# Two halves of a low-part split moved from VectorE to GpSimd in a two-layer decoder trunk

**Profiler page.** One profiled execution on the slowest core, in us unless ns is written; L12 is line 12 of the kernel. 1 busy time (PEld: TensorE's weight loads), 2 busy tenths in 40 slices (PEclk: granted clock), 3 DMA queues, 4 the chain that ended last, 5 costly groups with the idle time before them and its releaser, 6 DMA issues.

```text
span 740.6 us, 8857 instructions
## 1 busy us (share of the span) xinstructions
PE 693.7 (94%) x3404; PEld 398.5 (54%) x3404; DVE 280.6 (38%) x516; ACT 174.5 (24%) x309; POOL 18.3 (2%) x30
## 2 busy tenths in 40 slices
PE   6999999899999999997999999999999999998883
PEld 5888778633543543332488878776343453442331
DVE  2439984701231121221552798662121321221225
ACT  3216432311311311110230534342121122101101
POOL 4000000100000000000020000000000000000001
PEclk9999999799999999999999999977999999999997
DMA  9974039969999999999984330993999998999981
GB/s 335 348 244 153 1 156 422 365 274 412 410 408 397 388 420 420 423 419 421 397 270 168 114 115 29 400 421 141 425 403 421 416 423 350 423 421 423 419 362 58
DMA packets 45736, 240.94 MB, mean 325 GB/s; under 512 B 3424, under 2 KB 3616, under 8 KB 20992
## 3 DMA queue, kind: packets, MB, share of 16 engines
q1 hardware_dynamic: 44512, 238.21, 79.9%
q0 software_dynamic: 1040, 2.04, 1.1%
q10 hardware_dynamic: 144, 0.13, 0.1%
HBM read 239.32 MB, written 1.05 MB: 325 GB/s over the span
## 4 chain that ended last, share of the span: by engine, by line
PE 72%; DMA 14%; DVE 11%; ACT 2%; issue 1%; DVEq 0%; SPq 0%; ACTq 0%
PE psum L956 24%; DMA up_w<-in_w_up 13%; PE psum L699 13%; PE psum L987 11%; PE psum L914 5%; PE psum L719 4%; PE psum L726 4%; PE psum L939 3%; DVE piece_lo L1053 2%; PE psum L679 1%; DVE scores L1090 1%; PE psum L867 1%; PE psum L968 1%; ACT xT L625 1%; DMA x<-in_x 1%
## 5 line engine op out<-in xcount | busy, mean ns | idle before, releaser
L956 PE MATMUL psum<-up_w,xT 128*64 128x512 f32 x512 | 113.8, 594 | 9.1 <-DMA up_w<-in_w_up 9.1
L987 PE MATMUL psum<-down_w,scores 128*64 128x512 f32 x512 | 113.4, 595 | 0.6 <-ACT scores L634 0.6
L699 PE MATMUL psum<-piece_hi,hT_part 128*128 128x512 f32 x288 | 90.6, 396 | 0.7 <-DVE piece_lo L1053 0.7
L956 PEld LDWEIGHTS psum<-up_w,xT 128*64 128x64 f32 x512 | 37.1, 137 | 82.3 <-issue 66.2
L1370 DVE TENSOR_TENSOR y_lo<-psum,y_hi 128x512 fp32r<-128x512 f32 x32 | 22.1, 691 | 134.5 <-ACT y_hi L641 134.5
L987 PEld LDWEIGHTS psum<-down_w,scores 128*64 128x64 f32 x512 | 36.6, 137 | 64.6 <-issue 62.4
L956 PE MATMUL psum<-gate_a,xT 128*64 128x512 f32 x256 | 56.9, 594 | 4.6 <-DMA gate_a<-in_w_gate 4.6
L699 PEld LDWEIGHTS psum<-piece_hi,hT_part 128*128 128x128 f32 x288 | 53.0, 188 | 12.3 <-DVE piece_lo L1053 1.5
L956 PE MATMUL psum<-gate_b,xT 128*64 128x512 f32 x256 | 56.4, 593 | 0.0
L699 PE MATMUL psum<-piece_lo,hT_part 128*128 128x512 f32 x144 | 56.2, 390 | 0.0
L1355 DVE SCALAR_TENSOR_TENSOR work<-work,psum 128x512 f32<-128x512 f32 x16 | 11.0, 688 | 117.5 <-ACT work L632 117.5
(11 more groups left out here) (221 smaller groups left out, 832.6 us busy)
## 6 DMA issues: line engine op xcount, KB each, us to landing
up_w<-in_w_up SPq DMA_DIRECT2D x32, 2048.0 KB, 13.1
down_w<-in_w_down SPq DMA_DIRECT2D x64, 1024.0 KB, 12.0
gate_b<-in_w_gate SPq DMA_DIRECT2D x32, 1024.0 KB, 13.0
gate_a<-in_w_gate SPq DMA_DIRECT2D x32, 1024.0 KB, 16.2
up_w<-in_w_in SPq DMA_DIRECT2D x6, 2048.0 KB, 11.1
down_w<-in_w_in SPq DMA_DIRECT2D x4, 2048.0 KB, 20.8
down_w<-in_w_out SPq DMA_DIRECT2D x4, 2048.0 KB, 8.1
up_w<-in_w_in SPq DMA_DIRECT2D x4, 1024.0 KB, 8.3
```

The lines of the kernel that those rows point to most:

```text
L699: ins = pe.matmul(o, src[a][:, c, t * P:(t + 1) * P], w[b][:, c, :], start=(c == 0 and n == 0), stop=(c == DC - 1 and n == len(parts) - 1))
L956: ins = pe.matmul(psum[e * SLOTS:(e + 1) * SLOTS, bank, :], xT[:, c, k:k + SLOTS], w[:, e, c, :], start=(c == 0), stop=(c == DC - 1))
L987: ins = pe.matmul(psum[e * SLOTS:(e + 1) * SLOTS, 2 + n, :], heT[:, c, e * SLOTS:(e + 1) * SLOTS], down_w[:, e, c, n * COLS:(n + 1) * COLS ...
```

**Timings so far.**

- median of 3 runs: 742.49 us (741.86 to 742.87)
- profiled execution: 742.43 us, its span 740.6 us
- mean granted TensorE clock: 0.975 of full speed
- busy: PE, DVE, ACT, POOL: 693.7, 280.6, 174.5, 18.3 us
- low-part subtractions on DVE: 20 in all, 2281 to 2293 ns each
- chain that ended last: PE 72%, DMA 14%, DVE 11%, ACT 2%

**Task.**

```python
# D_MODEL = 1024, SEQ = 256, DEPTH = 2, float32
def hybrid_layer(x, ...):
    h = rms_norm(x, norm1)
    z = h @ w_in                      # za | bq | bk | bv | cq | ck | cv | cg
    a_out = causal_spatial_gating(jax.nn.gelu(za), a_ln_g, a_ln_b, a_ws, a_bs)
    b_out = dilated_attention(heads(bq, 8), heads(bk, 8), heads(bv, 8))
    ro = retention(rotary(heads(cq, 4), pos), rotary(heads(ck, 4), pos), heads(cv, 4))
    c_out = jax.nn.silu(cg) * (group_norm(ro) * ret_gn)
    x = x + jnp.concatenate([a_out, b_out, c_out], axis=-1) @ w_out
    return x + hier_moe(rms_norm(x, norm2), ...)   # top group, then top 2 of its experts
# two layers, then a final rms_norm
```

**Change tried.** For CVG and BV the subtraction of the second half (chunks 4 to 7) is done by GpSimd, with the same operands and the same operation, in the order CVG, BV, behind its scaling of the router's weights. Each waits only for ScalarE's high part of that half. The halves on VectorE are counted by one semaphore, those on GpSimd by another, and TensorE waits for the one that belongs to the half.

```diff
--- before.py
+++ after.py
@@ -270,7 +270,7 @@
         turn_copied_a, turn_copied_d = signal("turn_copied_a", 6), signal("turn_copied_d", 6)
 
         hT_hi_ready, hT_split = signal("hT_hi_ready", 5), signal("hT_split", 1)
-        piece_hi_ready, piece_split = signal("piece_hi_ready", 10), signal("piece_split", 10)
+        piece_hi_ready, piece_split, piece_split_pool = signal("piece_hi_ready", 10), signal("piece_split", 8), signal("piece_split_pool", 2)
         projected = signal("projected", 6)
         proj_copied_a, proj_copied_d = signal("proj_copied_a", 6), signal("proj_copied_d", 5)
         scored, masked, exped = signal("scored", 2), signal("masked", 2), signal("exped", 2)
@@ -338,6 +338,16 @@
 
         HI_AFTER = {CVG: ZA + 1, BV: CQK + 1, 6: CVG + 1, 7: BV + 1}
 
+        POOL_PARTS = {(CVG, 1): 1, (BV, 1): 2}
+        DVE_PARTS = {part: k + 1 for k, part in enumerate((j, b) for j in SPLIT for b in range(2) if (j, b) not in POOL_PARTS)}
+
+        def part_split(eng, l, j, b):
+
+            if (j, b) in POOL_PARTS:
+                eng.wait_ge(piece_split_pool.sem, piece_split_pool.at(l, POOL_PARTS[j, b]))
+            else:
+                eng.wait_ge(piece_split.sem, piece_split.at(l, DVE_PARTS[j, b]))
+
         def piece_arrived(eng, l, j):
             eng.wait_ge(piece_loaded[j].sem, piece_loaded[j].at(l, 16))
 
@@ -479,6 +489,12 @@
 
                 pool.wait_ge(route_params_loaded.sem, route_params_loaded.at(l, route_params_loaded.turn))
                 pool.tensor_tensor(rw[:], rw[:], gain2[:].unsqueeze(2).to_broadcast([P, DC, ROUTE]), ALU.mult).then_inc(rw_scaled.sem, 1)
+
+                for j in (CVG, BV):
+                    half = slice(None), slice(4, 8)
+                    pool.wait_ge(piece_hi_ready.sem, piece_hi_ready.at(l, 2 * SPLIT[j] + 2))
+                    pool.tensor_tensor(piece_lo[j][half], piece[j][half], piece_hi[HI_BUFFER[j]][half].bitcast(F32),
+                                       ALU.subtract).then_inc(piece_split_pool.sem, 1)
 
                 if l == DEPTH - 1:
                     break
@@ -693,7 +709,7 @@
                             between()
                         if wait and (c % 4 == 0 or c == chunks[0]):
 
-                            pe.wait_ge(piece_split.sem, piece_split.at(l, 2 * SPLIT[j] + c // 4 + 1))
+                            part_split(pe, l, j, c // 4)
                         for n, (a, b) in enumerate(parts):
                             src = mix_a if j > BV and c < 2 else hT_parts
                             ins = pe.matmul(o, src[a][:, c, t * P:(t + 1) * P], w[b][:, c, :], start=(c == 0 and n == 0),
@@ -1185,7 +1201,6 @@
                 split_lo(CVG, 0)
                 copy_piece(CQK, qkc[:, 2:4, :].rearrange("p c t -> p (c t)"))
                 copy_probs(0)
-                split_lo(CVG, 1)
 
                 dve.wait_ge(spatial_done.sem, spatial_done.at(l, 1))
                 w0 = work0[:, 0:T * A_W].rearrange("p (t g d) -> p t g d", t=T, g=4)
@@ -1209,7 +1224,6 @@
                 mask(1)
                 mixed_lo(mix_a[0][:], mix_a[1][:], 7, 2)
                 copy_piece(CVG, vgc[:, 1, :], rstd_in[:, 1:2])
-                split_lo(BV, 1)
                 norm_probs(1)
 
                 dve.wait_ge(inner_ready.sem, inner_ready.at(l, 1))
```

**Outcome.** Slower: a run takes 1.3% more time than it did.

| | before | changed |
|---|---|---|
| median | 742.17 us (740.97 to 742.87) | 750.86 us (749.6 to 751.64) |
| ratio | | 1.0126, 95% interval 1.0108 to 1.0144 |
| profiled execution, its span | 742.43, 740.6 us | 750.26, 748.4 us |
| busy: PE, DVE, ACT, POOL | 693.7, 280.6, 174.5, 18.3 us | 692.1, 280.9, 174.5, 39.9 us |

The kernel became 1.26% slower. VectorE gave away four subtractions of 2.28 us, 9.1 us of work, and its busy time did not fall: 280.9 us after 280.6. The timeline of the changed kernel in the first layer, in the columns of the earlier trace rows to which these lines answer, shows why: VectorE's division took far longer, and the time for which an instruction is held counts as busy.

A forecast was written before the change was run, and what follows sets the result against it. TensorE was taken to set the pace where the change acts, with VectorE nearly level. About 4 us net lost per layer, 8 us in two, gave 742.5 + 8 = 750.5 us, range 743 to 755.

The forecast's parts named there:

- VectorE's division is held by GpSimd: At the softmax division: GpSimd's subtraction and VectorE instructions reading two SBUF tiles exclude each other, as with a two-element instruction (2.21 us).
- GpSimd needs 4.7 us: Each moved subtraction: about 4.7 us on GpSimd, estimated as twice its 2.33 us for 128x1024, against 2.29 us on VectorE.
- Who comes first was left open: At the softmax division: GpSimd first stops TensorE for 4.5 us; VectorE first makes GpSimd end 1.5 us after TensorE's need.
- the 2 to 3 us more: If VectorE is first, the BV half behind CVG's holds up the gating and the rotary step by 2 to 3 us more.
- A layer loses about 4 us net: In each of two layers, whichever engine comes first at the division, the kernel loses about 4 us net, 8 us together.
- The gain of 1.1 us from the old waits: TensorE's waits for CVG's second low half (0.33 us) and the decays (about 0.2 us) vanish in each layer, 1.1 us in all.
- The expert stage does not give it back: After the changed pieces: expert loads start behind them, so the 8 us lost in two layers is not regained.
- the branch where VectorE is first: VectorE keeps its turn until its own subtraction ends at 68.75 us; GpSimd ends near 73.4, 1.5 us after TensorE's need.

**Why the change made the kernel slower, and how the prediction stood.**

**The cause.** A GpSimd operation with two SBUF inputs and a VectorE operation that reads two tiles of SBUF (the memory in which the pieces and the scores lie) don't run at the same time. ScalarE completes the high part of the piece with the retention group's value and gate (CVG) just as VectorE is about to divide the softmax's scores by their sums. GpSimd started its 4.51 us subtraction 0.05 us ahead of that division, whose 1.83 us became 6.14; TensorE, which needs the divided scores at once, stood still for 4.1 us in each of the two layers, 8.2 us in all. With that half alone on GpSimd the kernel took 751.58 us, no less than with both. With GpSimd told to wait for the division it took 742.74 us against 741.26 before. And a GpSimd operation of no use, put at that moment into the kernel before, with all low parts left on VectorE, made it 750.38 us: the meeting costs the time, not the hand-over of the work. That operation read one tile twice and held the division all the same. A GpSimd operation with a single input was not tried.

**The forecast was right in its direction, its mechanism and its size**: 750.5 us with 743 to 755, measured 750.86. That the size agrees so closely is partly luck, since two terms that the prediction lacked partly cancel in the profiled executions: 3.7 us lost to a lower clock, 2.4 us regained in the second layer's routing. Point by point:

- *VectorE's division is held by GpSimd, as a two-element VectorE instruction was at the end of the program (2.21 us, ending with GpSimd's operation).* Right for the division. The Trainium skill, "SBUF — State Buffer", section "Who interferes with whom", says that VectorE instructions with two SBUF inputs contend with GpSimd instructions that read SBUF, and that one with at most one SBUF input, outside the modes that use both port pairs, does not. The traces agree with both: 5.005 us for the held first part of the division, and 1.23 us, its usual time, for the rotary product that reads one SBUF and one PSUM tile while GpSimd was at work. The two-element instruction from which the prediction reasoned reads a single SBUF tile and was held all the same, so it was no example of the case that it stood for; no run tried why it was held.
- *GpSimd needs 4.7 us.* Measured 4.51 us, and 3.60 us where both inputs were the same tile.
- *Who comes first was left open, at about 4 us a layer either way.* GpSimd did, in both layers, by 0.05 to 0.07 us. With GpSimd first the divided scores had been forecast at 71.2 us and came at 70.7; TensorE's standstill of 4.5 us was 4.1. With VectorE first, GpSimd's half was to come 1.5 us after TensorE's need. Where GpSimd was made to start behind the division, TensorE waited 1.36 us for it. That was with the half of the attention's value piece (BV) left on VectorE, so the 2 to 3 us more that the prediction put on BV behind it were not tried.
- *A layer loses about 4 us net.* Too low, and the missing term is TensorE's clock. It stood at 0.50 of full speed (1.2 of 2.4 GHz) from 72 to 75 us in the first layer and from 434 to 440 us in the second, where the kernel before has 1.00. From the transposes of the probabilities to the rotary swap matmuls, which follow the first half of CVG's product, TensorE needed 9.37 us instead of 8.07 (8.40 less the old wait of 0.33) in the first layer and 10.45 instead of 8.09 in the second, 3.7 us in all. That this is the clock's doing shows in the kernel with the useless GpSimd operation: in its second layer TensorE waited 3.2 us, the clock stayed at 1.00, and the stretch took 8.45 us as before.
- *The gain of 1.1 us from the old waits.* It was there and was drowned: the waits of 0.33 us for the half are gone, and between the swap matmuls and the first attention output TensorE gained 0.35 us in each layer. The sum to the second layer's attention output is 8.2 + 3.7 - 0.7 - 0.7 = 10.5 us, less the 0.2 us given back between the layers (next point), 10.3 us. The two traces stand 10.5 us apart there (463.65 and 474.13 us).
- *The expert stage does not give it back.* Right for the first layer: its first expert load is issued 4.7 us later (107.59 instead of 102.86), the kernel is 4.72 us behind where its routing begins, and 4.5 us when the second layer starts. Not so in the second layer. In its routing the profiled execution of before ran at 0.50 for 12 us and that of the changed kernel at 0.81 for 9, and the distance fell from 10.5 to 8.1 us. Whether that follows from the shift or differs from execution to execution was not tried; the medians stand 8.7 us apart.
- *The half of BV was feared only in the branch where VectorE is first.* In the changed kernel it cost next to nothing, since it became ready only after the gating product was done. Alone on GpSimd it made the kernel 748.23 us: it began 0.04 us ahead of the gating product, which went from 0.69 to 5.08 us, and TensorE waited 2.9 us in each layer for the work behind it.

**What to carry to other kernels.**

Before VectorE's work is moved to GpSimd, look at which VectorE instruction begins when GpSimd's operands become ready: if both have two SBUF inputs, one waits for the whole of the other, and the length of GpSimd's single instruction sets how late VectorE's comes (here 4.51 us, of which TensorE felt 4.1). If the meeting can't be avoided, let GpSimd start behind the urgent instruction (742.74 instead of 751.58 us here) or cut its work into short instructions (746.66 instead of 750.86 us). Neither was faster than leaving the work on VectorE (741.26 and 740.98 us beside them). VectorE's busy time hides such a loss, since it counts the held time as work; compare the duration of the same line before and after.

**What the runs showed of the hardware that was not expected.**

- The hold ends a little before GpSimd's recorded end. What was left of VectorE's held instruction after its own usual time put its start 0.15 us before that end for the division (5.005 us instead of 0.69) and 0.14 us before it for the gating product beside BV's half (5.08 instead of 0.69).
- A wait does not always bring the lower clock: after two waits of 3.2 us in one execution the granted clock was 0.50 in one layer and 1.00 in the other, and the same stretch took 10.52 and 8.45 us.
- The hold changes hands at each instruction, even between two queues that both have work: with quarters of 128x512 GpSimd and VectorE alternated, and four quarters took 8.46 us beside a busy VectorE.
- It holds either engine: GpSimd's 4.51 us became 6.29 and 6.50 us where VectorE's 128x2048 subtraction had begun 0.40 and 0.23 us earlier.
- GpSimd's 128x2048 fp32 subtraction took 4.51 us with two input tiles and 3.60 us with one tile read twice. The latter also wrote f32 instead of fp32r; which of the two made it faster was not tried.
